# A decoder layer on eight cores: re-dealing the steps around the merge stage, the second norm and the statistics

### What is the reference?

```python
h = x * (1 + sc1) + sh1
q, k, v, pool_in, ga, gb = split(h @ w_in)
# branch A: three groups of dilated windowed attention, mixed by their softmax denominators
branch_a = att @ w_branch_att
# branch B: trailing means over 2/4/8/16 tokens, less the token, a map per group
branch_b = pg @ w_branch_pool
merged = sigmoid(ga) * branch_a + sigmoid(gb) * branch_b
x = layer_norm(alpha * x + g1 * (merged @ w_out), ln1_g, ln1_b)
h2 = x * (1 + sc2) + sh2
ffn = (silu(h2 @ w_gate) * (h2 @ w_up)) @ w_down
x = layer_norm(alpha * x + g2 * ffn, ln2_g, ln2_b)
```

### What does the change do?

The merge handles a pair of a feature tile and a token tile per unit: two gate matmul groups, the attention branch's group, the pooling branch's group, then two sigmoids, two products and a sum. The change splits a unit into `gates` (the first three groups with the sigmoids and the first product) and `close` (the pooling branch's group and the rest), and begins the stage with the gates of unit 0, then those of unit 1, then both closes. In the second half the last two band groups run without steps of `bg` between them; the steps left over go two by two behind merge units, where before they ran ahead of the stage, and the loads of x are issued after them. In the second sequence the left-over steps go between the units of the first two attention slots. The statistics of `pair_feed` are visited when six are waiting rather than five. In the closing group three steps rather than two follow each gate-and-up unit, at most one follows a unit of the first down-projection quarter, and the norms of the last two quarters begin with four and two subtractions of the mean ahead of the first scaling.

```diff
         def p1_units(hf):
...
-            return pr_[0] + pr_[1] + bd[0] + pr_[2] + bd[1] + pr_[3] + bd[2] + bd[3]
+            return pr_[0] + pr_[1] + bd[0] + pr_[2] + bd[1] + pr_[3], bd[2] + bd[3]
...
-            if len(pfeed["q"]) > 4:
+            if len(pfeed["q"]) > 5:
                 pair_pe(3)
...
-        def ln2_steps(b, t0, c0, w, si):
+        def ln2_steps(b, t0, c0, w, si, lead=1):
...
-            out = []
+            out = [lambda m=m: ln_center(m, c0, w, si) for m in range(lead - 1)]
             for m in range(KC + 1):
                 def one(m=m):
                     if m > 0:
                         fin(m - 1)
-                    if m < KC:
-                        ln_center(m, c0, w, si)
+                    if m + lead <= KC:
+                        ln_center(m + lead - 1, c0, w, si)
...
-                    def u(m=m, tt=tt):
+                    def gates(m=m, tt=tt):
...
+                    def close(m=m, tt=tt):
+                        mi, si = m % 2, 2 * (tt % 2)
+                        sga, sgb, sbp = st["a"], st["b"], st["p"]
+                        b_b = new_bank()
+                        mm_group(b_b, (0, 512), [(wv(sbp, kk, mi * 128, 128), aT2.A(kk * 1024 + tt * 512, [[1, 512]])) for kk in range(KC)],
...
-                    units.append(u)
-            return units
+                    units.append((gates, close))
+            (g0, c0), (g1, c1) = units[0], units[1]
+
+            def both(f, h):
+                def u():
+                    f()
+                    h()
+                return u
+            return [g0, both(g1, both(c0, c1))] + [both(f, h) for f, h in units[2:]]
...
             if hf == 1:
-                run(p1_units(1), bg, 1)
+                head, rest = p1_units(1)
+                run(head, bg, 1)
+                run(rest)
             d1 = d1_units(b, hf)
-            if hf == 0:
-                run(d1[:2], bg, 2)
-                d1 = d1[2:]
             while bg:
-                bg.pop(0)()
+                d1.pop(0)()
+                for f in bg[:2]:
+                    f()
+                bg = bg[2:]
             x_loads(b, hf)
...
             for u in units[3:]:
                 u()
-                bg.pop(0)()
-                bg.pop(0)()
+                for _ in range(3):
+                    bg.pop(0)()
...
                     if q == 0:
-                        for _ in range(min(len(bg), 1 + m % 2)):
+                        if bg:
                             bg.pop(0)()
...
-                            bg = ln2_steps(b, t0, 512, 256, 1)
+                            bg = ln2_steps(b, t0, 512, 256, 1, 5)
...
-            return bg + ln2_steps(b, t0, 768, 256, 0)
+            return bg + ln2_steps(b, t0, 768, 256, 0, 3)
...
                 run(qk_units(0) + v_units(0), bg, 2)
-            while bg:
-                bg.pop(0)()
...
+            if b > 0:
+                for i in range(2):
+                    late = spread(bg[4 * i:4 * i + 4] if i == 0 else bg[4:], len(fills[i]))
+                    fills[i] = [f for j, f_ in enumerate(fills[i]) for f in [f_] + late[j]]
             att_all(fills + last)
```

More of the change, by code:

```diff
@@ L1005, in u @@
                                  reads=[r_watt] + [r_attT[kc][2 * hf + tt] for kc in range(2)])
[L1006 to L1011, removed]
                         si = 2 * (tt % 2)
@@ L1018, in u @@
                              reads=[ps_reg[b_a], r_sg[si]], writes=[r_t12[si]])
+                    def close(m=m, tt=tt):
[3 more added lines that the diff above has]
+                        mm_group(b_b, (0, 512), [(wv(sbp, kk, mi * 128, 128), aT2.A(kk * 1024 + tt * 512, [[1, 512]])) for kk in range(KC)],
+                                 reads=[r_w[sbp]] + [r_ for kk in range(KC) for r_ in aT2.R(kk * 1024 + tt * 512, 512)])
+                        if mi == 1 and tt == 1:
+                            for s_ in (sga, sgb, sbp):
+                                wfree(s_)
                         k.op(DVE, lambda: nc.vector.tensor_tensor(t12_t[:, si + 1, :], psum[b_b][:, :], sg_t[:, si + 1, :], ALU.mult),
```

### What did one profiled run look like?

How to read it: one execution, slowest core, us unless ns; L and a number is a source line. 1 busy time by engine, 2 the same in 40 slices (tenths; PEclk the granted TensorE clock), 3 DMA queues, 4 the chain that set the end, 5 groups by cost and what they waited for, 6 DMA issues and landing times.

```text
span 1992.4 us, 33361 instructions; the slowest of 8 cores (1987.8 to 1992.4 us)
## 1 busy us (share of the span) xinstructions
PE 1909.0 (96%) x11824; PEld 988.7 (50%) x11824; DVE 890.8 (45%) x1446; ACT 806.7 (40%) x1395; POOL 139.9 (7%) x268
## 2 busy tenths in 40 slices
PE   1999999999999999999999999999999999999996
PEld 1666744444446544444455675444444554444444
DVE  0446553552324535525265655345332363552326
ACT  0555442651026427410276644256101642651036
POOL 1101000000000000100000000000000000001000
PEclk9999999999999999999999999999999999999998
DMA  9966443444454735557452124444443474449302
GB/s 198 230 119 124 96 137 64 75 75 78 71 85 91 195 68 113 86 116 164 69 119 53 31 46 113 81 72 66 84 80 69 81 201 90 75 68 152 67 1 85
DMA packets 60113, 193.48 MB, mean 97 GB/s; under 512 B 6960, under 2 KB 9008, under 8 KB 58672
## 3 DMA queue, kind: packets, MB, share of 16 engines
q0 software_dynamic: 38016, 136.20, 40.0%
q1 hardware_dynamic: 21936, 55.14, 8.5%
HBM read 300.24 MB, written 18.87 MB: 160 GB/s over the span
## 4 chain that ended last, share of the span: by engine, by line
PE 91%; ACT 3%; DVE 2%; issue 2%; DMA 2%; POOL 0%; DVEq 0%; ACTq 0%; SPq 0%; POOLq 0%
PE ps L379 66%; PE ps L1102 15%; PE ps L1129 3%; PE ps L631 2%; DMA T<-xT 1%; PE ps L1133 1%; PE ps L887 1%; PE ps L601 1%; PE ps L834 1%; DMA wring<-w_ada 1%; DVE T L920 1%; DVE T L521 0%; PE ps L746 0%; PE ps L422 0%; ACT L852 0%
## 5 line engine op out<-in xcount | busy, mean ns | idle before, releaser
L379 PE MATMUL ps<-T,wring 128*128 128x512 bf16 x3200 | 710.7, 379 | 7.2 <-DVE T L759 4.4
L379 PEld LDWEIGHTS ps<-T,wring 128*128 128x128 bf16 x3200 | 312.6, 98 | 386.8 <-issue 11.4
L379 PE MATMUL ps<-hT,wring 128*128 128x512 bf16 x1792 | 411.9, 383 | 16.0 <-ACT hT L475 12.9
L1087 ACT ACTIVATE sg_t<-ps 128x512 f32<-128x512 f32 x176 | 103.5, 596 | 531.0 <-PE ps L379 525.1
L1102 PE MATMUL ps<-T,wring 128*128 128x512 bf16 (+1 forms) x1472 | 310.7, 370 | 0.2 <-DVE T L1088 0.2
L1088 DVE TENSOR_TENSOR T<-ps,sg_t 128x512 bf16<-128x512 f32 x176 | 121.0, 691 | 411.9 <-PE ps L379 366.0
L1036 DVE SCALAR_TENSOR_TENSOR T<-ps,GA,T 128x512 f32<-128x512 f32 (+1 forms) x264 | 193.7, 734 | 207.0 <-PE ps L1102 149.0
L379 PEld LDWEIGHTS ps<-hT,wring 128*128 128x128 bf16 x1792 | 172.9, 99 | 224.8 <-issue 30.7
L1102 PEld LDWEIGHTS ps<-T,wring 128*128 128x128 bf16 x1472 | 142.5, 98 | 163.1 <-issue 5.9
L379 PE MATMUL ps<-wring,hT 128*128 128x256 bf16 x1792 | 205.7, 276 | 0.8 <-ACT u_t L514 0.3
L379 PEld LDWEIGHTS ps<-wring,hT 128*128 128x128 bf16 x1792 | 182.5, 108 | 23.7 <-issue 2.5
(11 more groups left out here) (106 smaller groups left out, 1328.6 us busy)
## 6 DMA issues: line engine op xcount, KB each, us to landing
wring<-w_gate POOLq DMA_DIRECT2D x40, 512.0 KB, 5.2
wring<-w_up POOLq DMA_DIRECT2D x40, 512.0 KB, 7.0
T<-xT SPq DMA_DIRECT2D x32, 512.0 KB, 7.2
wring<-w_down POOLq DMA_DIRECT2D x32, 512.0 KB, 7.0
T<-xT SPq DMA_DIRECT2D x14, 1024.0 KB, 11.2
outT<-T SPq DMA_DIRECT2D x56, 256.0 KB, 2.6
wring<-w_ada POOLq DMA_DIRECT2D x24, 512.0 KB, 12.6
wring<-w_pi POOLq DMA_DIRECT2D x16, 512.0 KB, 5.3
```

Source lines behind the costliest of these rows:

```text
L379: fns = [lambda lhsT=lhsT, rhs=rhs, i=i: nc.tensor.matmul(psum[bank][:, cols[0]:cols[1]], lhsT, rhs, start=(i == 0), stop=(i == n - 1)) fo ...
L1087: k.op(ACT, lambda: nc.scalar.activation(sg_t[:, si, :], psum[bg][:, :], AF.Silu), reads=[ps_reg[bg]], writes=[r_sg[si]])
```

### How long did it take before?

| | before |
|---|---|
| time, median of 3 runs | 1994.68 us (1994.43 to 1997.86) |
| profiled execution, time and span | 1993.49 us, 1992.4 us |
| TensorE matmul busy (PE) | 1909.0 us, 96% of the span |
| VectorE busy (DVE) | 890.8 us, 45% |
| ScalarE busy (ACT) | 806.7 us, 40% |
| granted TensorE clock, mean of this core | 0.992 |
| the same, 1014 to 1060 us (second sequence's projections and entry of attention) | 0.96 |
| the same, 1935 to 1992.4 us (closing stretch) | 0.91 |
| chain that ended last | PE 91%, ACT 3%, DVE 2%, issue 2%, DMA 2% |

### What happened to the run time?

Faster: a run takes 0.73% less time than it did.

The changed kernel took 1981.97 us (median) against 1994.92 us for the kernel before on the same chip, a ratio of 0.9927 (95% interval 0.9915 to 0.9940): 12 to 17 us less. In three of its seven executions one die ran at a granted clock of 0.85 to 0.91 and the kernel took 2147 to 2272 us; the ratio goes by the other four (1979.66 to 1981.97 us). The profiled execution's slowest core spans 1978.6 us; the mean span of the eight cores fell from 1990.7 to 1976.6 us.

What follows compares the result with a forecast made beforehand. TensorE, busy 96% of the span, bounds the kernel, so only its idle time can be won: 7.2 + 3 + 1 + 0.5 to 1, about 12 us, giving 1983.0 us, 8 times in 10 between 1979.0 and 1989.0.

Steps and rivals of the forecast that it cites:

- First halves: Merge entries: two units' gates first bring the pooling matmul about 4 us later, winning 4.4 of 5.5 us of waits.
- Second halves: Merge entries: with two units' gates first, the pooling branch's wait for band evacuations goes, winning 2.8 us.
- Attention of the second sequence: Entry into attention: dealing out left-over norm steps gives back 3 of 4.0 us, 2.5 idle plus 1.5 slower matmuls.
- Statistics visits: Waits on line 887: later visits remove perhaps 1 us.
- Closing stretch: Waits on line 834 at the end: 0.5 to 1 of 3.7 us won.
- Steps and x loads moved into the merge: Merge: some 20 us more on VectorE and ScalarE has room; later x loads still have half of the stage.

### Why was the prediction right, and where it was off?

Forecast was 1983.0 us, about 12 us less: 7.2 us of TensorE's waits at the four merge entries, 3 at the second sequence's entry into attention, 1 of the statistics visits, 0.5 to 1 of the closing stretch. Measured was 1982.0 us, and a ratio that means 12 to 17 us less. TensorE does bound the kernel, and what it won is, for the most part, its own idle time at the places that were named. The main cause is the four merge entries: the stretches from a merge's first matmul to the close of the first feed-forward block are 3.50, 2.58, 3.88 and 2.59 us shorter, 12.6 of 14.0 us by the mean span of the cores.

- **First halves: forecast 4.4 us for two, by the gates ahead, which let the matmul that needs the pooling bands come later than VectorE's last work on them.** Right in the mechanism, low in the size, which is 7.4. VectorE starts the last of that work as late as before, 6.3 us behind the first gates; the matmul comes 8.0 us behind them, where it came 6.7 before, and waits no more. With the gates ahead alone, in the kernel before, these stretches fell by 3.25 and 3.63 us; with the old order put back alone into the changed kernel they lost 4.3 and 2.5 us. Of the 3.0 us that the forecast lacks, about 1.9 are the clock. Behind the wait of 2.39 us TensorE ran at a granted clock of 0.75 for six us, and sixteen matmuls took 4.82 us instead of 3.62; that came on two cores of eight in the first merge and, behind a wait of 2.0 us, on seven in the third, at 1.7 us each. The forecast counted this at the attention entry and not here. Another 0.5 belong to the statistics, and some 0.6 stay unexplained. What stands between the band evacuations on VectorE in these halves are the products of attention's own normalisation (line 674, 0.7 us each), not steps of the second norm.
- **Second halves: forecast 2.8 us for two, also by the gates ahead.** Here the mechanism was wrong, and the size too: 2.6 us each, of which some 0.25 belong to the statistics. The gates ahead do nothing here: with the old order put back alone, the second halves of the changed kernel took 131.64 and 131.65 us, against 131.64 with the gates ahead. And alone in the kernel before the gates ahead made these halves 0.6 and 1.1 us longer. The old norm steps held up both the evacuations of the bands, on VectorE and ScalarE, and then the first sigmoids; moving only the matmuls trades a wait of 1.4 us for data and one of 0.6 us for a bank for a single wait of 2.18 us for a bank. What is left as the cause is the moved steps: with none of them between the last two band groups, and the left-over ones behind the merge's units, ScalarE ends the evacuations 0.5 us behind the first gates instead of 5.2, and loads the sigmoid's table at 2.0 instead of 11.5. No run parts these two moves, or the later loads of x, from each other. The forecast also left the 0.6 us out of the sum.
- **Attention of the second sequence: forecast 3 us, from a wait of 2.5 and a lowered clock of 1.5 behind it.** Measured 2.0 by the mean of the cores, and 2.6 when the steps alone were put back ahead of it. Right in the place and the cause, too large in the size. The wait of 2.5 us stood on all eight cores, but the clock fell behind it on two of them only, the core of the trace among them. On the cores whose clock stayed up through the whole stretch it took 170.25 us before (two cores) and 169.3 to 169.6 after (five): 0.9 us, since new waits of 0.5 to 0.7 us came in the slots that took the steps. The rest of the 2.0 is the clock, which also fell near the stretch's end, on five cores before and on three after; why it falls there is not shown.
- **Statistics visits: forecast 1 us.** About 0.25 us in each of the first halves' first norms, from these halves with and without the later visits (132.17 to 131.92 and 131.94 to 131.69 us), the same taken for the second halves, and 0.2 in the closing group: 1.2 together. The forecast looked for it in the waits ahead of a visit, which fell by only 0.4 (2.0 to 1.6 us); in a first norm, and in the closing group's, one visit of TensorE falls away (three before, two after). In the other second norms their number stays and only their place moves.
- **Closing stretch: forecast 0.5 to 1 us gained.** This term failed. The waits that it named, for the statistics' copies, did fall, from 3.7 to 1.7 us. But TensorE now waited 2.8 us for the last products, where it had waited 0.2, and on two cores of eight the clock fell behind that too. Of the four edits in the closing group only the three norm steps per feed-forward unit, one more for VectorE and ScalarE than before, stand ahead of these products. With the closing group alone put back, the wait was 0.2 us and the stretch 0.85 us shorter, a size that is within what this stretch varies by.
- **Steps and x loads moved into the merge: forecast to find room.** They did: no wait on either is in TensorE's list after the change, though the median landing of the x loads rose from 7.2 to 9.5 us on core 3.

The terms that were too small (2.5 us in the first halves, most of it the clock, and 1.9 in the second ones, the statistics taken off both) add 4.4 us, and those too large (closing, attention) take about 2 back; that the total came out near is in part luck.

### What carries over to other kernels?

When the first matmul of a stage waits for evacuations, look at what stands in the evacuating engines' queues: putting other matmuls ahead helps only if those matmuls' own consumers are not queued behind the same work. An idle gap of TensorE is worth more than its length in some executions, since the clock may fall behind it; add that to the price of every gap, not only of the one where the trace of one core happens to show it, and read from all cores how often it comes. A forecast from the trace of the slowest core takes for the rule what was that core's chance: at the attention entry the clock fell there and on one other. To size a term of 1 or 2 us, compare one stretch on all cores; the whole time can't tell it.

### What did the runs show of the hardware?

The same wait at the same place lowers the clock on some cores and not on others. Behind the first merge's wait (2.39 us) it fell on two cores of eight in the kernel before and on seven with the old merge order in the changed kernel; behind the third merge's it fell on seven before (2.00 us on core 3) and on none with the old order (2.36 us). Behind the wait of 2.51 us at the second sequence's entry into attention it fell on two cores in the kernel before, on all eight with the gates ahead alone and on seven with the left-over steps put back ahead of attention. Each fall cost about 1.7 us in the merge stretch, 136.49 against 134.80 us on two cores of one execution with the old merge order. The Trainium skill, "TensorE: Matmul & The Clock Gate", part 1, says that what the gate watches runs on its own and does not start with the kernel, so that the same kernel shows different numbers of slow matmuls at its start; these counts, from places far behind the start, agree.

A table load of ScalarE took 1.28 us wherever it stood, 24 times on core 3 in each of the kernels before and after. The Trainium skill, "ScalarE: Activation LUTs", section "What ACT_TABLE_LOAD costs", gives about 1283 ns, which agrees. The drain of about 1380 ns that it adds to every switch is not seen here: with the gates ahead alone a norm step ended at 664.63 us, the load ran from 664.65 to 665.93 and the sigmoid began at 665.95.
